# Expert token loads and result stores of a diffusion backbone: issued by ScalarE instead of GpSimd

**Profiler page.** How to read it: one execution, slowest core, us unless ns; L and a number is a source line. 1 busy time by engine, 2 the same in 40 slices (tenths; PEclk the granted TensorE clock), 3 DMA queues, 4 the chain that set the end, 5 groups by cost and what they waited for, 6 DMA issues and landing times. The chain is left out here.

```text
span 2016.7 us, 39832 instructions
## 1 busy us (share of the span) xinstructions
PE 1906.3 (95%) x14661; PEld 1551.0 (77%) x14662; DVE 1120.4 (56%) x1760; ACT 752.6 (37%) x1296; POOL 431.3 (21%) x360
## 2 busy tenths in 40 slices
PE   7899999999999999999999998899998998999994
PEld 5888888888886478887878776678887886888871
DVE  3676777677674644224222367755458558553437
ACT  4533442443331122221223102654547547553331
POOL 0245334435422222121112154000000000000003
PEclk9899999999999999999999999999999999999996
DMA  7333234224325353243223515975669769754354
GB/s 264 107 119 120 71 118 140 84 91 146 106 83 187 107 164 105 77 150 115 87 94 97 196 43 185 327 252 184 202 205 322 230 199 321 258 190 162 100 178 172
DMA packets 184793, 320.53 MB, mean 159 GB/s; under 512 B 26113, under 2 KB 77209, under 8 KB 184555
## 3 DMA queue, kind: packets, MB, share of 16 engines
q1 hardware_dynamic: 170283, 286.00, 43.2%
q0 software_dynamic: 8144, 28.84, 3.8%
q10 hardware_dynamic: 6128, 2.30, 0.4%
HBM read 284.41 MB, written 32.67 MB: 157 GB/s over the span
## 5 line engine op out<-in xcount | busy, mean ns | idle before, releaser
L1328 PE MATMUL pp<-whi,xTh 128*128 128x512 f32 (+1 forms) x1152 | 441.1, 383 | 9.2 <-issue 4.3
L2078 ACT ACTIVATE whi<-wring 128x1024 fp32r<-128x1024 f32 (+1 forms) x324 | 313.6, 979 | 347.3 <-PE pp L1330 297.5
L1329 PE MATMUL pp<-whi,xTl 128*128 128x512 f32 (+1 forms) x1152 | 429.4, 373 | 1.6 <-issue 1.6
L1330 PE MATMUL pp<-wlo,xTh 128*128 128x512 f32 (+1 forms) x1152 | 429.8, 373 | 0.0
L2732 DVE TENSOR_TENSOR wlo<-wring,whi 128x1024 fp32r<-128x1024 f32 (+1 forms) x180 | 209.3, 1163 | 196.0 <-ACT whi L2078 144.6
L1328 PEld LDWEIGHTS pp<-whi,xTh 128*128 128x128 f32 x1152 | 217.2, 189 | 49.8 <-issue 9.7
L1330 PEld LDWEIGHTS pp<-wlo,xTh 128*128 128x128 f32 x1152 | 217.0, 188 | 38.5
L1329 PEld LDWEIGHTS pp<-whi,xTl 128*128 128x128 f32 x1152 | 217.6, 189 | 37.1 <-issue 2.5
L1328 PE MATMUL pp<-whi,hTh 128*128 128x512 f32 x503 | 203.2, 404 | 4.7 <-DVE hTl L2754 2.4
L2741 DVE TENSOR_TENSOR wlo<-wring,whi 128x1024 fp32r<-128x1024 f32 (+1 forms) x144 | 159.0, 1104 | 69.5 <-ACT whi L2078 58.8
L1330 PE MATMUL pp<-wlo,hTh 128*128 128x512 f32 x503 | 197.3, 392 | 0.0
(11 more groups left out here) (350 smaller groups left out, 3144.9 us busy)
## 6 DMA issues: line engine op xcount, KB each, us to landing
wring<-in_moe_w_gu SPq DMA_DIRECT2D x320, 256.0 KB, 4.1
wring<-in_ada_w SPq DMA_DIRECT2D x80, 512.0 KB, 4.7
wring<-in_moe_w_down SPq DMA_DIRECT2D x160, 256.0 KB, 3.7
wring<-in_ffn_w_gu SPq DMA_DIRECT2D x80, 256.0 KB, 2.9
wring<-in_dn_w_in SPq DMA_DIRECT2D x124, 128.0 KB, 3.0
wring<-in_ffn_w_down SPq DMA_DIRECT2D x40, 256.0 KB, 3.0
expert_in<-zeros SPq DMA_DIRECT2D x36, 256.0 KB, 3.3
wring<-in_ada_first SPq DMA_DIRECT2D x32, 256.0 KB, 6.8
```

The lines of the kernel that those rows point to most:

```text
L1328: pe.matmul(out, hi[:, c0 + c, tt], wh, start=(first and c == 0), stop=False)
L1329: pe.matmul(out, lo[:, c0 + c, tt], wh, start=False, stop=False)
L1330: mm = pe.matmul(out, hi[:, c0 + c, tt], wl, start=False, stop=(last and c == nk - 1))
L2078: act.activation(whi[:, hs, 0:nk, 0:w], wring[:, ring_v.slot(k), 2 * s:2 * s + nk, 0:w], ACT.Copy)\
```

**Old kernel.**

| what | value |
|---|---|
| time, median of 3 | 2017.62 us (2015.2 to 2018.17) |
| time of the profiled execution | 2018.17 us |
| its span | 2016.7 us |
| PE busy | 1906.3 us, 95% |
| DVE busy | 1120.4 us, 56% |
| ACT busy | 752.6 us, 37% |
| POOL busy | 431.3 us, 21% |
| DMA queue q1 (the one that SP issues to) | 286.00 MB, 43.2% of 16 engines |
| DMA queue q0 (software, the one that POOL issues to) | 28.84 MB, 3.8% |
| DMA queue q10 (the one that ACT issues to) | 2.30 MB, 0.4% |

**Task.**

```python
def moe_swiglu(h, router_w, w_gu, w_down):
    probs = jax.nn.softmax((h @ router_w).astype(jnp.float32), axis=-1)
    top_p, top_i = lax.top_k(probs, TOP_K)                 # TOP_K = 2
    top_p = top_p / jnp.sum(top_p, axis=-1, keepdims=True)
    gates = jnp.sum(jax.nn.one_hot(top_i, N_EXPERTS) * top_p[..., None], axis=-2)
    y = jnp.zeros_like(h)
    for e in range(N_EXPERTS):                             # 8 experts, D_FF_E = 1408
        y = y + gates[..., e:e + 1] * swiglu(h, w_gu[e], w_down[e])
    return y
...
x = layer_norm(ALPHA * x + g2 * y, ln_g, ln_b)             # behind it, and the output
```

**Modification.** ACT issues the loads of tokens and the stores of results itself. `load_tokens` moves from POOL to ACT: the next expert's tiles are loaded when ACT is through with the second column group (j == 1) of the current expert, and of the first expert only tiles 1 and up are loaded (its tile 0 is made by matmuls with `pick`; the count for it is given by hand). In `y_out` ACT copies a tile to `ybuf`, waits for that copy, and issues the store; before it writes `ybuf` it waits that the stores of the half before have landed. POOL keeps the scatter and the final gather, for which it waits that all stores have landed; its loop over the experts and `row_turn` are gone.

```diff
--- before.py
+++ after.py
@@ -392,7 +392,7 @@
             upd_x_ps upd_y_ps inv_upd kdec_ready rhs_ready solve_ps s_read_ps s_add_ps vn_ready o_upd z_side
             s_upd sp_ready state_in state_out sqo_done sso_done rno_step og_step ogT_ps oT_ready res_ps res_step
             ln_step ln_rstd poolT_ps poolT_sb pool_ps route_step route_act final_out pool_const
-            xt_upper xs_zero slot_hi hrow_ready xs_scattered x_parked x_back hcol_ps hcol_ready tbl_ready row_turn
+            xt_upper xs_zero slot_hi hrow_ready xs_scattered x_parked x_back hcol_ps hcol_ready tbl_ready y_in
             end_rows end_act end_res end_out g1_in ln0_rows_in g2_in ln0_in h_tiles 
             ln0_x ffn_res ksum raw_in combo_step mid_rows_in gs_in pool_bias_in h2_rows_in
             a2_in pw_scaled x2_step first_ps first_sb first_in """.split()
@@ -476,12 +476,6 @@
             return eng.value_load(tbl[0:1, 0, bass.ds(e + 1, 1)], min_val=1, max_val=T)
 
         gate_diag = hbuf.rearrange("p t n -> p (t n)").rearrange("p (t i n) -> p t i n", t=T, i=2)
-
-        def slot_row(tile):
-
-            if isinstance(tile, int):
-                return tile * P
-            return tile.with_bounds(min_val=0, max_val=SLOTS - 1) * P
 
         def next_expert(eng, rn, rc, n, n2):
 
@@ -1733,39 +1727,12 @@
                 for i in range(2):
                     pool.indirect_dma_start(xs_dram[:, :], bass.IndirectOffsetOnAxis(ap=pos[:, i, t:t + 1].bitcast(U32), axis=0),
                                             hrow[:, t, :], None).then_inc(S["xs_scattered"], 16)
-            pool.wait_ge(S["xs_scattered"], 160)
-            pool.wait_ge(S["x_parked"], 16 * T)
-            f = F[1]
-
-            def load_tokens(first, n, c):
-
-                with pool.Fori(first, n) as t:
-                    pool.dma_start(xs_stage[:, bass.ds(t, 1), :].rearrange("p a d -> p (a d)"),
-                                   xs_dram[bass.ds(slot_row(c + t), P), :]).then_inc(f["xs_in"], 16)
-
-            n0 = pool.value_load(tbl[0:1, 0, 0:1], min_val=1, max_val=T)
-            load_tokens(0, n0, 0)
-            rn, rc = expert_counts(pool, n0)
-            with pool.Fori(0, 8) as e:
-                n, c = this_expert(pool, rn, rc)
-                n2 = next_count(pool, e)
-                pool.wait_ge(f["xs_in"], (c + n) * 16)
-                pool.wait_ge(f["xsT_ps"], 2 * (c + n))
-                pool.sem_inc(S["row_turn"], 1)
-                load_tokens(0, n2, c + n)
-                for a in range(2):
-                    with pool.Fori(0, n) as t:
-                        pool.wait_ge(f["y_copied"], c * 2 + n * a + (t + 2))
-                        pool.sem_inc(S["row_turn"], 1)
-                        pool.dma_start(ys_dram[bass.ds(slot_row(c + t), P), 512 * a:512 * a + 512],
-                                       ybuf[:, bass.ds(t, 1), :].rearrange("p a d -> p (a d)")).then_inc(f["y_out"], 16)
-                    pool.wait_ge(f["y_out"], (c * 2 + n * (a + 1)) * 16)
-                    pool.sem_inc(S["row_turn"], 1)
-                next_expert(pool, rn, rc, n, n2)
             total = pool.value_load(tbl[0:1, 1, 8:9], min_val=8, max_val=SLOTS - 1)
             ahead = total * 2 + 3
             pool.wait_ge(F[1]["xTl_ready"], ahead)
-            pool.sem_inc(S["row_turn"], 1)
+            pool.wait_ge(F[1]["y_out"], total * 32 + 1)
+            pool.sem_inc(S["y_in"], 1)
+            pool.wait_ge(S["y_in"], 1)
             for t in range(T):
                 for i, dst in enumerate((yA, yB)):
                     pool.indirect_dma_start(dst[:, t, :], None, ys_dram[:, :],
@@ -1786,7 +1753,7 @@
             for l in range(2):
                 for n in ("hTh_ready", "xTh_ready", "y_copied"):
                     act.sem_inc(F[l][n], 1)
-            act.sem_inc(S["row_turn"], 1)
+            act.sem_inc(F[1]["y_out"], 1)
             act.wait_ge(S["once_ps"], 1)
             act.wait_ge(S["mod_zero"], 2)
             act.activation(cs[:, :, 0:2], PP[3][:, 0:16].rearrange("p (r k) -> p k r", r=2), ACT.Silu)\
@@ -2064,6 +2031,12 @@
                 scan(h)
             act.wait_ge(S["state_out"], 32 * H + 1)
 
+            def slot_row(tile):
+
+                if isinstance(tile, int):
+                    return tile * P
+                return tile.with_bounds(min_val=0, max_val=SLOTS - 1) * P
+
             def ffn(l):
                 f = F[l]
 
@@ -2103,6 +2076,13 @@
                         act.activation(whi[:, hs, :, :], wring[:, ring_v.slot(k), 2 * (m % 2):2 * (m % 2) + 2, :], ACT.Copy)\
                             .then_inc(S["slot_hi"], 1)
 
+                def load_tokens(n, c, first=0):
+
+                    with act.Fori(first, n) as t:
+                        act.dma_start(xs_stage[:, bass.ds(t, 1), :].rearrange("p a d -> p (a d)"),
+                                      xs_dram[bass.ds(slot_row(c + t), P), :])\
+                            .then_inc(f["xs_in"], 16)
+
                 def xs_high(i, t, g, b):
                     act.wait_ge(f["xsT_ps"], 2 * (i + t) + (g + 1))
                     act.activation(xTh[:, 4 * g:4 * g + 4, t * P:(t + 1) * P],
@@ -2130,15 +2110,18 @@
                             with act.If(n > t):
                                 one()
 
-                def y_out(e, c, n, a):
+                def y_out(c, n, a):
                     for t in range(T):
                         b = t if a == 0 or t > 1 else 5 + t
 
                         def one(t=t, b=b):
                             act.wait_ge(f["down_ps"], c * 2 + n * a + (t + 1))
 
-                            act.wait_ge(S["row_turn"], 3 * e + c * 2 + ((n + 3) if a else 1))
+                            act.wait_ge(f["y_out"], (c * 2 + n * a) * 16 + 1)
                             act.activation(ybuf[:, t, :], bank(b), ACT.Copy).then_inc(f["y_copied"], 1)
+                            act.wait_ge(f["y_copied"], c * 2 + n * a + (t + 2))
+                            act.dma_start(ys_dram[bass.ds(slot_row(c + t), P), 512 * a:512 * a + 512], ybuf[:, t, :])\
+                                .then_inc(f["y_out"], 16)
                         if t == 0:
                             one()
                         else:
@@ -2154,12 +2137,17 @@
                     high(1, 0)
                     high(1, 1)
                 else:
+                    act.sem_inc(f["xs_in"], 16)
                     for g in range(2):
                         xs_high(0, 0, g, 6 + g)
                     act.wait_ge(S["tbl_ready"], 1)
                     n0 = act.value_load(tbl[0:1, 0, 0:1], min_val=1, max_val=T)
                     for t in range(1, T):
                         with act.If(n0 > t):
+                            if t == 1:
+                                act.wait_ge(S["xs_scattered"], 160)
+                                act.wait_ge(S["x_parked"], 16 * T)
+                                load_tokens(n0, 0, 1)
                             for g in range(2):
                                 xs_high(0, t, g, 6 + g)
 
@@ -2178,6 +2167,7 @@
                         high_after(4 * j + 3, e, c, n)
                         if l and j == 1:
                             n2 = next_count(act, e)
+                            load_tokens(n2, c + n)
                     for m in range(12):
                         high_after(24 + m, e, c, n)
                         if m == 0:
@@ -2191,7 +2181,7 @@
                             with act.If(n2 > t2):
                                 xs_high(c + n, t2, g, xs_bank(m))
                         if m in (5, 11):
-                            y_out(e, c, n, m // 6)
+                            y_out(c, n, m // 6)
                     return n2
 
                 if l:
```

**Outcome.** Run time went up by 0.54%.

The changed kernel took 2026.87 us (median of 5, 2022.51 to 2032.31) where the kernel before took 2016.73 us (median of 5, 2012.38 to 2018.17): a ratio of 1.0054, 95% interval 1.0034 to 1.0074 (the ratio counts all ten executions of the changed kernel, with a median of 2027.6). The profiled execution of the changed kernel has a span of 2029.1 us, 12.4 over that of before.

What follows compares the result with a forecast made beforehand. PE was taken to bound experts with two or three tiles, arriving weights the one-tile experts. From 2017.6 us, 1 exposed, 0.5 saved on the first load and 2.1 at the gather gave 2016.0 us, range 2011.5 to 2021.0.

Steps and rivals of the forecast that it cites:

- Two-tile experts: the issues fit in ACT's idle time, no cost: Two-tile experts: 1.4 us of ACT transfers per half fit its idle time, four weight halves being held ahead; no cost.
- 0.7 us per transfer: Each transfer on ACT: 0.40 us issue, with the wait for its own copy and address arithmetic estimated at 0.7 us.
- One-tile experts: 1 us exposed, at worst 8.4 us: One-tile experts: 12 transfers take 8.4 us of ACT time against 18 to 22 us idle per stretch; 1 us counted exposed.
- the slower case: One-tile experts: ACT's issues make weight splits late, PE waits for each; 8.4 us exposed, 2023.4 us; chance of slower 0.25.
- The first tile's load is gone: 0.5 us: First expert: the first tile's 512 KB load disappears, 1.6 us of DMA time, of which 0.5 us counted as gain.
- The gather starts 2.1 us earlier: End of the expert loop: ACT's last store issue ends near 1967.3, gather starts about 1969.6, 2.1 us earlier.
- the sum: Whole kernel: 2017.6 + 1 (one-tile experts) - 0.5 (first tile's load) - 2.1 (earlier gather) = 2016.0 us.

**Why the prediction was wrong.**

The main cause of the outcome: at the jump that closes ACT's loop, ACT's instruction queue had no time to spare, though ACT itself was idle. Before each store ACT's queue waits for the copy that the store sends off, some 0.7 us per tile, and so it comes later to that jump, which it makes once per pair of experts. Over the jump ACT gets no work for microseconds: before, the first work behind it starts 5.0 to 6.5 us after the first result copy, and with the change 7.7 to 9.0. In the expert behind it PE uses up the four split weight halves held ahead before ACT has split the fifth, waits 1.8 to 2.5 us, and its clock is granted at half for a part of the time that follows. The three experts behind a jump (the third, fifth and seventh) made 13.3 of the 16.6 us that the expert loop lost in the traces. Four measurements bear it out:

- with the stores put back on GpSimd and the loads left on ACT the ratio to before was 0.9997 (0.9988 to 1.0007), with the stores alone on ACT 1.0034 (1.0022 to 1.0046);
- with all transfers on ACT and its loop written out, so that there is no jump (nor the table load of 1.28 us behind it), 1.0009 (1.0001 to 1.0018), where the change had 1.0054;
- in the kernel before, 2.4 us of added copies on ACT in front of the jump cost nothing (1.0005, 0.9993 to 1.0017), and the same copies with one wait of the queue behind them 1.0072 (1.0058 to 1.0085), with no transfer on ACT;
- the wait for each result copy alone, in the kernel before, cost 1.0032 (1.0023 to 1.0042).

The Trainium skill, in "Advanced Engine Details and Errata", section "Sequencer Loop", lists that the sequencer pushes an engine instruction into a queue for engine instructions, where it waits for its semaphores and resources, and that other engine instructions can be read and queued while microcode executes a control instruction. The added copies fit that: with 2.4 us of them the table load came 5.04 us after the first copy, without them 5.03.

The Trainium skill, in "Runtime: NRT & Kernel Launch", section "Instruction fetch mechanics", says that a taken branch to a target outside the instructions held has to fetch them by DMA first. The trace agrees as far as it goes: the gap of 5.41 us between the last store issue and the table load has transfers of the instruction queues in it, and with the loop written out the gap is 0.6 us with none; such transfers occur elsewhere in both traces too, so the gap's tie to them is not shown by itself. The Trainium skill, in "Advanced Engine Details and Errata", section "Control Flow Timing", gives about 51 ns for a branch and about 108 ns for a compare-and-branch; the gap measured here is far longer.

Point by point:

- "Two-tile experts: the issues fit in ACT's idle time, no cost." This is the step that failed. ACT is indeed idle half of that time, and it was right that PE bounds there. But the idle time at the jump is not slack: in the trace of the kernel before, ACT is idle 3.97 us in front of the first work behind the first jump (the table load), and what ended that idle time is "issue", no semaphore that the profile shows. As 2.4 us of added copies fitted into it and delayed nothing, it was the queue that took the time. From the copy in front of the jump to the end of the fifth half's split it was all one chain, and PE came to it about 1 us after it was ready at the first jump (an estimate for the kernel before: PE was done with expert 2 at 1419.7, four halves of 2.7 us later is 1430.5, and the fifth half was split at 1429.4). With the change it was split 2.8 us later, counted from the first copy, and PE waited 1.78 us; at the third jump the kernel before already waited 0.6 us. I had taken shares of busy time of whole experts for the slack of a single place.
- "0.7 us per transfer." The issue takes 0.34 us where 0.40 was assumed, and a copy with its store 1.26 us per tile where 1.15 was. The size was fair, but it was charged to ACT's idle time, and it had to be charged to the queue in front of the jump.
- "One-tile experts: 1 us exposed, at worst 8.4 us." The place was wrong in the main. They differ by -1.1, 0.0 and +2.4 us. In two of them, the fourth and sixth, PE does wait once for a weight half, 1.43 and 1.44 us, but because of the two copies and stores at the end of the two-tile expert in front. That the time lies near the slower case, about 10 us between the medians, is luck: the mechanism given for it is not the one that cost the time.
- "The first tile's load is gone: 0.5 us." Not shown. The first expert takes 60.1 us before and 59.0 with the change, but in the three kernels that kept this load and all other transfers on GpSimd (with added copies on ACT, the same with a wait, or a wait for each result copy) it takes 59.3, 62.3 and 57.7 us. That spread is wider than the gain looked for.
- "The gather starts 2.1 us earlier." It came 1.6 us earlier, counted from the first copy of the last half, and the first of the gathers was 0.9 us shorter (0.99 us against 1.92), which the sum had no term for; PE came to the final products 2.75 us earlier. Right in kind, and in size for what PE gained. The last store was 2.88 us from issue to gather where GpSimd's took 4.07, but the copies with their waits are spread over more time.
- The last expert's three tiles cost 2.1 us that the sum had no term for. ACT's copies came 1.3 us apart where before three took 1.55 us together, and PE waited up to 1.6 us for a PSUM bank that a copy had to empty. The last expert takes 143.6 us with the change, and as much with only the stores on ACT or with ACT's loop written out; before it takes 141.5.

Two things stay open. The distance over the jump grew at the second jump by 3.4 us, though one tile's wait and issue explain only about 1.1 of it; over the kernels it varies from 3.9 to 9.0 us, with a longer loop body in some, and no run tells length from chance. And the sixth expert is 2.4 to 3.7 us longer wherever stores are on ACT, also without the jump. A part is PE's wait at its head (1.16 to 1.44 us); with only the wait for each copy that is 0.29 us, and the expert is still 1.9 us longer. With the change another part is the clock, granted at 0.50 from 1722 to 1724 us, near the expert's end, where the kernel before has 1.00; PE's wait just in front is 1.89 us in the one and 1.90 in the other, so why it fell only in one is not known.

**What to carry to other kernels.**

Do not count an engine's idle time as slack before looking at whether its instruction queue is free as well. Look for idle time released by "issue" at a loop's head. In front of it 2.4 us of work on the engine was free here (1.0005), while a wait in the queue for the engine's own result, as is needed to issue a DMA on it, delayed everything behind the jump (1.0072). Two ways out cost little in this kernel: stores on an engine that has nothing urgent (0.9997, here GpSimd), or the loop of the engine that feeds TensorE written out (1.0009).

**What was not expected of the hardware.**

- Over ACT's jump back it is 3.9 to 6.5 us from the first result copy to the next work where no wait holds the queue; with the loop written out it is 3.0 us behind a two-tile expert, the waits and issues of two stores included (1419.89 - 1416.91). 2.4 us of engine work in front of the first jump left 5.03 us at 5.04.
- A wait of 1.8 us of PE cost 3.7 us in its expert: behind it the granted clock was 0.66 over 2.7 us and 0.73 over the next 3, and PE's busy time in the expert rose by 2.0 us. Behind a wait of 1.43 us in the next expert the clock stayed at 1.00.
- A 256 KB store issued by ACT occupies its queue for 0.34 us; the wait for the copy before it takes longer, about 0.7 us.
